# One weight load for two prompt tiles: projections of the third pass worked in the second, kept in DRAM, and the expert search by quarters

**Trace summary.** One profiled execution on the slowest core, in us unless ns is written; L12 is line 12 of the kernel. 1 busy time (PEld: TensorE's weight loads), 2 busy tenths in 40 slices (PEclk: granted clock), 3 DMA queues, 4 the chain that ended last, 5 costly groups with the idle time before them and its releaser, 6 DMA issues.

```text
span 1892.5 us, 20822 instructions
## 1 busy us (share of the span) xinstructions
PE 1469.2 (78%) x7541; PEld 704.7 (37%) x7541; DVE 1085.4 (57%) x2812; ACT 458.2 (24%) x1105; POOL 838.9 (44%) x776
## 2 busy tenths in 40 slices
PE   7989898987799767869778998678779765555554
PEld 7544565435633222433347433233433321111111
DVE  3422287047567554772577573763953579954554
ACT  1121422112111433340221115233330222221111
POOL 0000000006432487673445322675753457777774
PEclk9998877998899878889889998778979887778888
DMA  9984454769999999999999999799899979999996
GB/s 300 321 246 163 152 150 142 237 207 357 400 397 379 329 339 367 379 368 373 396 343 400 398 388 349 274 355 381 315 332 355 398 272 375 392 384 409 409 409 274
DMA packets 248789, 625.16 MB, mean 330 GB/s; under 512 B 17748, under 2 KB 55828, under 8 KB 248504
## 3 DMA queue, kind: packets, MB, share of 16 engines
q0 software_dynamic: 110736, 402.88, 56.1%
q1 hardware_dynamic: 137952, 220.96, 33.4%
HBM read 611.55 MB, written 12.23 MB: 330 GB/s over the span
## 4 chain that ended last, share of the span: by engine, by line
PE 45%; DVE 17%; POOL 15%; DMA 11%; issue 6%; ACT 4%; SPq 1%; DVEq 0%; ACTq 0%
PE bank L617 24%; POOL BIG L537 15%; PE bank L574 7%; DMA wbuf<-in_w_in_dram 6%; PE bank L680 6%; DMA BIG<-in_peer_v_dram,BIG 5%; DVE BIG L1355 5%; PE bank L657 3%; ACT BIG L1028 3%; DVE BIG L1597 1%; PE bank L905 1%; ACT L1028 1%; DVE BIG L1613 1%; PE bank L626 1%; DVE BIG L1625 1%
## 5 line engine op out<-in xcount | busy, mean ns | idle before, releaser
L537 POOL DMA_INDIRECT BIG<-in_peer_u_dram,BIG x384 | 428.6, 1116 | 800.0 <-DVEq L1751 458.4
L574 PE MATMUL bank<-BIG 64*64 64x512 f32 x3072 | 485.6, 750 | 253.8 <-DMA BIG<-in_peer_v_dram,BIG 187.0
L617 PE MATMUL bank<-wbuf,BIG 128*128 128x512 f32 x1152 | 523.6, 611 | 18.5 <-DMA wbuf<-in_w_in_dram 14.7
L1355 DVE CUSTOM_DVE_ANT_0 BIG<-BIG 128x1024 f32<-128x1024 f32 x384 | 458.3, 1222 | 93.2 <-DMA BIG<-in_peer_u_dram,BIG 91.5
L537 POOL DMA_INDIRECT BIG<-in_peer_v_dram,BIG x384 | 407.3, 1061 | 231.0 <-PE bank L574 127.6
L617 PEld LDWEIGHTS bank<-wbuf,BIG 128*128 128x128 f32 x1152 | 219.9, 195 | 317.0 <-issue 300.5
L574 PEld LDWEIGHTS bank<-BIG 64*64 64x64 f32 x3072 | 114.1, 153 | 569.3 <-issue 361.2
L1028 ACT ACTIVATE BIG<-bank 128x512 f32<-128x512 f32 (+5 forms) x231 | 118.1, 540 | 638.1 <-PE bank L617 295.9
L1028 ACT ACTIVATE BIG<-cst,small 128x64 f32<-128x64 f32 x384 | 112.0, 339 | 357.8 <-DVE small L1350 357.4
L680 PE MATMUL bank<-BIG,wbuf 128*128 128x128 f32 x1152 | 145.5, 292 | 35.0 <-DMA wbuf<-in_w_in_dram 23.4
L680 PEld LDWEIGHTS bank<-BIG,wbuf 128*128 128x128 f32 x1152 | 142.0, 207 | 45.1 <-issue 19.4
(11 more groups left out here) (161 smaller groups left out, 954.2 us busy)
## 6 DMA issues: line engine op xcount, KB each, us to landing
wbuf<-in_w_in_dram SPq DMA_DIRECT2D x108, 1024.0 KB, 10.3
wbuf<-in_w_ssm_br_dram SPq DMA_DIRECT2D x24, 1024.0 KB, 6.5
wbuf<-in_peer_wq_dram SPq DMA_DIRECT2D x24, 1024.0 KB, 13.7
wbuf<-in_w_attn_br_dram SPq DMA_DIRECT2D x12, 1024.0 KB, 11.8
wbuf<-in_w_out_dram SPq DMA_DIRECT2D x12, 1024.0 KB, 10.7
BIG<-in_state_ssm_dram SPq DMA_DIRECT2D x16, 512.0 KB, 7.0
out_s_ssm_dram<-BIG SPq DMA_DIRECT2D x16, 512.0 KB, 3.7
BIG<-in_peer_u_dram,BIG POOLq DMA_INDIRECT x384
```

The source lines that it names most:

```text
L537: pool.indirect_dma_start(slot, None, table, bass.IndirectOffsetOnAxis(ap=eidx[:, col:col + 1], axis=0)).then_inc(done, 16)
L574: last = mm(acc[i][64 * half:64 * half + 64, :], dg[rows, :], vslot[k][rows, 512 * half:512 * half + 512], start=False, stop=False, skip_g ...
L617: last = mm(dst[:, :], lhs[:, HALF * h + k, :], w[:, k, :], start=(first and h + k == 0), stop=(end and h == 1 and k == HALF - 1))
L1355: nc.vector.tensor_tensor_reduce(uslot[s], uslot[s], H[k // BLOCKS], 1.0, 0.0, ALU.mult, ALU.add, dots[k % 2][:, j:j + 1]).then_inc(dot_do ...
```

**Timings so far.**

- median of 3 runs (lowest, highest): 1888.95 us (1886.81, 1896.14)
- profiled execution, time and span: 1894.25 us, 1892.5 us
- TensorE, VectorE, GpSimd, ScalarE busy: 1469.2, 1085.4, 838.9, 458.2 us
- moved by DMA, mean rate: 625.16 MB, 330 GB/s
- gathers of rows (384 of `peer_u`, 384 of `peer_v`): 402.88 MB
- loads of `w_in`, 108 of 1 MB: 10.3 us each from issue to landing

**Computes.**

```python
def token_mixer(x, pos, past, w_in, ...):
    proj = jnp.einsum('bld,de->ble', x, w_in)          # 1024 -> 7012 columns
    q, k, v, qi, ki, wi, z, xbc_raw, dt_raw, gate_pre = jnp.split(proj, offs, axis=-1)
    ...                                                # rope, dsa_attend
    y_ssm, conv_new, ssm_new = ssm_branch(xbc_raw, z, dt_raw, conv_prev, ...)
    ya = attn @ w_attn_br;  ym = y_ssm @ w_ssm_br
    mixed = gates[:, :, 0] * ya + gates[:, :, 1] * ym
    return mixed @ w_out, ...
def peer(x, wq, keys1, keys2, u, v):                   # per block of tokens
    q = (xb @ wq).reshape(PEER_BLOCK, PEER_HEADS, PEER_QDIM)
    s1 = q[..., :half] . keys1;  s2 = q[..., half:] . keys2
    v1, i1 = lax.top_k(s1, 16);  v2, i2 = lax.top_k(s2, 16)
    top_s, top_i = lax.top_k(v1[..., :, None] + v2[..., None, :], 16)
    act = gelu(einsum('td,thkd->thk', xb, u[expert]))
    return einsum('thk,thkd->td', softmax(top_s) * act, v[expert])
h = layer_norm(DN_ALPHA * x + mix);  y = layer_norm(DN_ALPHA * h + peer(h))
```

**Change tried.** The second pass reads both prompt tiles and works each of the 18 weight tiles for both. The second tile's results go through two staging buffers into a DRAM tensor; the third pass reads them back and has no projection. `TICKS_AT` becomes a table per pass. In the expert search, the first two query products are each followed by their own scores and search part, and the limit rises earlier.

```diff
-TICKS_AT = dict(dt=(0,), z=(1, 0), gates=(1, 0), xbt=(2,), y=(2, 1), late=(2, 1), last=(2,))
+SHARED = CC // 4 + 12
+REST = dict(dt=(0,), late=(2, 1), last=(2,))
+TICKS_AT = (REST, dict(REST, z=(1, 0), gates=(1, 0)), dict(REST, conv=(2,), qkv=(2,)))
...
+        self.works = (1, 2, 0)[n]
...
+            def keep_other(k):                                     # sync
+                if 0 <= k < SHARED:
+                    sp.wait_ge(sb_drained, SR + tile_done(k))
+                    sp.dma_start(kept_tiles[:, 512 * k:512 * k + 512], stage[k % 2]).then_inc(kept_out[k % 2], 16)
...
-                for i in range(CONVS):
-                    load(wtile(w_in, O_XBC + 512 * i), (sb_filled, at["conv"][1] + i + 1))
+                for i in range(CONVS if q.works else 0):
+                    load(wtile(w_in, O_XBC + 512 * i), (sb_filled, at["conv"][1] + q.works * (i + 1)))
+                    if n == 1:
+                        keep_other(i - 2)
...
+                if n == 1:
+                    for k in range(2):
+                        sp.wait_ge(kept_out[k], 16 * (SHARED // 2))
+                    sp.dma_start(GX, kept_tiles[:, 512 * (SHARED - 4):512 * SHARED]).then_inc(gates_back, 16)
                 for j in range(4):
-                    load(wtile(a["peer_wq"][0], 512 * j), (sb_filled, at["wq"][1] + (1, 2, 5, 6)[j]))
+                    if n == 1 and j == 2:
+                        sp.wait_ge(h_ready, n + 1)
+                        sp.dma_start(passes[2].xraw[:, :, 3:3 + P], kept_tiles[:, 0:512 * CONVS].rearrange("p (c t) -> p c t", c=CC)).then_inc(raw_back, 16)
+                        sp.dma_start(qkv, kept_tiles[:, 512 * CONVS:512 * CONVS + 2048]).then_inc(qkv_back, 16)
+                    load(wtile(a["peer_wq"][0], 512 * j), (sb_filled, at["wq"][1] + (1, 3, 5, 6)[j]))
+                if n == 1:
+                    sp.wait_ge(sb_filled, before[n, "end"][1])
+                    sp.dma_start(Z, kept_tiles[:, 512 * (SHARED - 8):512 * (SHARED - 4)]).then_inc(z_back, 16)
...
                 for _ in range(4):                                 # tensor
-                    product(xT, sf, sbank)
+                    bufs = []
+                    for m, x in enumerate(xs_of(q)):
+                        sf.give(row_tile(sbank(), x, bufs=bufs, free=m == q.works - 1))
                     step("qkv")
...
                 for j in range(2):
                     product(xT, sf, sbank)
-                    step("wq")
-                scores((0, 1), vf, vbank)
+                    steps.at("wq")
+                    scores((j,), vf, vbank)
...
                 steps.at("late")
+                steps.limit = q.n * BLOCKS + PART
                 scores((2, 3), sf, sbank)
                 phase("end")
                 steps.at("late")
-                steps.limit = q.n * BLOCKS + PART
-                steps.at("late")
-                if q.n + 1 < TILES:
-                    x_to_T(passes[q.n + 1])
+                if q.first:
+                    x_to_T(passes[1])
...
+            def keep_other(k):                                     # scalar
+                if k >= 2:
+                    act.wait_ge(kept_out[k % 2], 16 * (k // 2))
+                src = bank()
+                sd.give(f(stage[k % 2], src[:, :]))
...
-                for _ in range(2):                                 # vector
-                    step("wq")
-                for quarter in range(2):
+                steps.at("wq")
+                for part in range(2):
                     src = bank()
-                    own(cp(sc[:, quarter * 512:(quarter + 1) * 512], src[:, :]), vd)
-                own.settle()
-                pick(q.n, 0, lambda: steps.at("late"))
-                steps.limit = q.n * BLOCKS + PART
-                pick(q.n, 1, lambda: steps.at("late"))
+                    own(cp(sc[:, part * 512:(part + 1) * 512], src[:, :]), vd)
+                    own.settle()
+                    rest = iter(("wq",) * (part == 0) + ("late",) * 4)
+                    pick(q.n, part, lambda: steps.at(next(rest)))
+                    steps.limit = q.n * BLOCKS + PART
```

More of the change, by code:

```diff
@@ L112, in __init__ @@
     def __init__(self, tick, limit, places):
-        self.tick, self.limit, self.places, self.n, self.seen = tick, limit, places, 0, []
+        self.tick, self.limit, self.places, self.n, self.seen, self.at_pass = tick, limit, places, 0, [], 0
     def run(self, times):
@@ L121, in at, with tick_places, fill_places @@
     def at(self, place):
-        share = self.places(place)
+        share = self.places(place, self.at_pass)
         self.run(share[self.seen.count(place) % len(share)])
         self.seen.append(place)
-def tick_places(place):
-    return TICKS_AT.get(place, (1,))
-def fill_places(place):
+def tick_places(place, n):
+    return TICKS_AT[n].get(place, (1,))
+def fill_places(place, n):
     return FILL_AT.get(place, (0,))
@@ L205, in build @@
         wbuf = [sb(f"wbuf{i}", HALF * 512)[:, :].rearrange("p (k n) -> p k n", k=HALF) for i in range(4)]
-        small = sb("small", 640)
+        small = sb("small", 672)
         LAY, CARRY, PEER = 18688, 3656, 2 * SLOTS * D
@@ L225, in build @@
         assert big[0] == LAY + CARRY
+        other_xT = stateT[:, 0:D].rearrange("p (k t) -> p k t", k=KC)
+        other_x = stateT[:, D:2 * D]
+        stage = [stateT[:, D + 512 * k:D + 512 * k + 512] for k in range(2)]
         uslot = [take(D) for _ in range(SLOTS)]
@@ L325, in build @@
         s8 = tiny(8)
-        dtr, dtv, dta, dtu, dtw, av = (tiny(SH) for _ in range(6))
+        dtr0, dtv, dta, dtu, dtw, av, dtr1 = (tiny(SH) for _ in range(7))
         acs, ex = tiny(2 * SH), tiny(3 * SH)
@@ L334, in build @@
         dots, gl, w8 = ([tiny(WB) for _ in range(2)] for _ in range(3))
+        kept_tiles = nc.dram_tensor("second_tile_kept", (P, SHARED * 512), F32, kind="Internal").ap()
         psum = [ctx.enter_context(nc.psum_tensor(f"bank{i}", [P, 512], F32)) for i in range(8)]
@@ L354, in build @@
         gates_ready = sem("gates_ready")
+        kept_out = [sem(f"kept_out{k}") for k in range(2)]
+        raw_back, qkv_back, z_back, gates_back = (sem(f"{s}_back") for s in ("raw", "qkv", "z", "gates"))
         seg_ready, seg_exp, mt_ready = sem("seg_ready"), sem("seg_exp"), sem("mt_ready")
@@ L375, in build @@
         for q in passes:
-            n, s, t = q.n, q.streams, q.t
+            n, s, t, w2 = q.n, q.streams, q.t, q.works
             ssd_v = 1 + G * 4 + G * (t > 0) + G * (t < 2) + 64 * s
             ssd_s = 5 + (33 if s else 4 * (t == 1))
-            for name, v, w in [("x", 0, 2), ("conv", 0, CONVS), ("rows", 3 * q.first, 0), ("dt", 0, 1), ("qkv", 0, 4),
-                               ("z", 0, 8 * (not q.first)), ("tails", 0, 6 * (t != 0)),
+            for name, v, w in [("x", 0, 2 * w2), ("conv", 0, CONVS * w2), ("rows", 3 * q.first, 0), ("dt", 0, w2), ("qkv", 0, 4 * w2),
+                               ("z", 0, 16 * (n == 1)), ("tails", 0, 6 * (t != 0)),
                                ("attention", 3 + KVH * 3, 2 + 5 * s + 3 * KVH), ("ya", 2, 0), ("ssd", ssd_v, ssd_s),
@@ L441, in store_new_rows, with tile_done @@
                     sp.dma_start(dst, qkv[:, o:o + n]).then_inc(kv_out[q.n], 16)
+            def tile_done(k):
+                name, j = ("conv", k) if k < CONVS else ("qkv", k - CONVS) if k < CONVS + 4 else ("z", k - CONVS - 4)
+                return before[1, name][1] + 2 * (j + 1)
+            def keep_other(k):
+                if 0 <= k < SHARED:
+                    sp.wait_ge(sb_drained, SR + tile_done(k))
+                    sp.dma_start(kept_tiles[:, 512 * k:512 * k + 512], stage[k % 2]).then_inc(kept_out[k % 2], 16)
             sp.dma_start(ident, a["table"][:, 0:P]).then_inc(const_in, 16)
@@ L456, in _ @@
                         sp.dma_start(cst[:, P:], a["table"][:, P:]).then_inc(const_in, 16)
-                for j in range(4):
-                    load(wtile(w_in, 512 * j), (sb_filled, at["qkv"][1] + j + 1))
+                for j in range(4 if q.works else 0):
+                    load(wtile(w_in, 512 * j), (sb_filled, at["qkv"][1] + q.works * (j + 1)))
+                    if n == 1:
+                        keep_other(CONVS + j - 2)
                 if q.first:
@@ L465, in _ @@
                     sp.dma_start(q.keys2[:, 1, :], a["peer_keys2"][0]).then_inc(keys_in, 16)
-                for j in range(8):
+                for j in range(8 if q.works else 0):
                     if q.first and j == 2:
@@ L471, in _ @@
                     load(wtile(w_in, O_Z + 512 * j if j < 4 else O_GATE + 512 * (j - 4)),
-                         (fill_done, j + 1) if q.first else (sb_filled, at["z"][1] + j + 1))
+                         (fill_done, j + 1) if q.first else (sb_filled, at["z"][1] + 2 * (j + 1)))
+                    if n == 1:
+                        keep_other(CONVS + 4 + j - 2)
                 for b in range(2):
```

(164 more changed lines are left out.)

**Estimate beforehand.** Gathers on the memory queues and TensorE's projections were taken as nearly balanced, the shared second projection as bound by TensorE. +95 - 21 - 30 - 15 - 8, about +20 us, gave 1908 us, range 1860 to 1945.

**After the run.** The changed kernel takes 1947.81 us (median of 10 runs, 1941.68 to 1954.33); the kernel before took 1890.32 us beside it. The ratio is 1.03, 95% interval 1.0276 to 1.0324: 57 us slower. The profiled executions differ by about as much (spans of 1948.4 and 1892.5 us).

A forecast was written before the change was run, and what follows sets the result against it.

The forecast's parts named there:

- memory and TensorE nearly balanced: Second and third passes' projections before the change: 391 and 393 GB/s, TensorE busy 175.40 of 191 and 172.47 of 186 us.
- the second projection's +95 us: Second pass's projection, working both tiles, becomes bound by TensorE: about 285 us in place of 191.
- the third pass's front: Projection emptied but with 24 expert steps, VectorE 155 us: 165 in place of 186, -21; a further -8 in the sum.
- the state stages: State stages of second and third passes: fewer expert steps lie in them, about -15 us each.
- the end: Behind the third pass's first norm: the earlier search takes some 15 us from a 60 us stretch.
- The saved transfers: About 28 MB less, some 70 us of queue time at 390 GB/s, not saved where the loads bind.
- the same gathers: Last 357 us of the kernel: the same gathers at 381 GB/s, so that stretch stays.
- The strongest way to the other side: Third pass's stages all follow the queues, 70 us of saved transfer return in full: about 1865 us; faster given 0.28.

**Why the prediction was right in its direction and too small in its size.**

**The main cause.** The kernel was forecast 20 us slower and became 57 us slower. The change moves 18 tiles of TensorE's work, about 127 us, from the third pass's projection into the second's, and TensorE already bounded that stretch: it was busy for 175.40 of 191 us and waited for weights for only 14.2 us. The forecast read a wait of 26.66 us there and called memory and TensorE nearly balanced; the 26.66 us were a load's time from issue to landing, and the longest wait of TensorE for weights was 4.0 us. The stretch became 303 us long, with TensorE busy for 302.67 us. Half of the second tile's matmuls left out, with all transfers kept, brought the stretch to 239 us and the kernel from 1947.81 to 1886.75 us, level with the kernel before. With the sharing undone and the reordered search kept the kernel took 1875.08 us, so the sharing, with the new places of the expert steps, costs about 73 us and the search gains about 16. The new places were not tried without the sharing.

**What failed.** The mechanism of the forecast, a second projection bound by TensorE, came. What failed is the size of its terms: the second projection's +95 us was +112, the third pass's front gave back 16 us and not 29, and the state stages 16 and not 30; the end gave 24 in place of 15.

**The saved transfers: right.** The forecast said that the 28 MB saved would not be saved where they bind. The total fell by 28.3 MB, but while TensorE was busy throughout, the queues fell from 391 to 266 GB/s. Over 303 us that leaves (391 - 266) x 303, 38 MB, of the former rate unused, more than was saved.

**The second pass's projection: +95 us forecast, +112 measured.** The forecast built the new length up from parts: 2 x 127 us of tiles, 23 us for 12 expert steps, and some 8 us of small work, about 285 us. The groups of TensorE by shape in that stretch after the change (x: matmuls; busy us, mean ns) show what the parts missed:

```profile
L660 PE MATMUL bank<-wbuf,BIG 128*128 128x512 f32 x384 | 168.8, 596 | 0.0
L730 PE MATMUL bank<-BIG,wbuf 128*128 128x128 f32 x768 | 90.2, 281 | 0.7 <-ACT BIG L1085 0.7
L615 PE MATMUL bank<-BIG 64*64 64x512 f32 x272 | 32.6, 600 | 0.0
L669 PE MATMUL bank<-BIG,cst 4*128 4x512 f32 x16 | 9.0, 639 | 0.0
```

A step is 16 of the matmuls of L615, so 272 are 17 steps in the stretch (there were as many before), 32.6 us and not 23. The tiles took 259.0 us (168.8 + 90.2) and not 254, and the bias rows of the gates alone, 9.0 us, are more than was left for all small work. The busy time of the stretch before needed no list of parts: 175.40 + 127 is 302.4, and 302.67 us was measured. That it fits so closely is partly luck: the bias rows of the second prompt tile, half of the 9.0 us, stand in neither term.

**The third pass's front: -29 us forecast (-21 for its projection, -8 around it), -16 measured.** The forecast named VectorE as the limit of the emptied projection and put 155 us of its work, 12 more steps among it, into 165 us. Here are VectorE's dot products of the expert steps in the front, two a step, before (907 to 1177 us) and after (1014 to 1268 us), by group (x count; busy us, mean ns):

```profile
L1355 DVE CUSTOM_DVE_ANT_0 BIG<-BIG 128x1024 f32<-128x1024 f32 x52 | 61.8, 1223 | 0.5 <-DMA BIG<-in_peer_u_dram,BIG 0.5
```

```profile
L1430 DVE CUSTOM_DVE_ANT_0 BIG<-BIG 128x1024 f32<-128x1024 f32 x76 | 90.3, 1221 | 4.5 <-DMA BIG<-in_peer_u_dram,BIG 4.3
```

There are 76 in place of 52, which is the 12 steps, and VectorE is busy for 204.20 of 254 us where it was busy for 173.66 of 270. The forecast had the growth of VectorE's work right: 173.66 us and 12 steps of 2.5 us are 203.7. What it had too small is the time in which VectorE stands idle: a front of 241 us (270 - 29) would have left 37 us, and 50 were measured. VectorE's longest waits in the front, and what GpSimd, which issues the gathers, waited for (us in total, times, longest):

```profile
DVE small L1425 <- ACT small L1085: 19.5, 15, 11.3
DVE BIG L1773 <- PE bank L1040: 8.8, 1, 8.8
DVE BIG L1430 <- DMA BIG<-in_peer_u_dram,BIG: 4.3, 4, 1.4
```

```profile
POOL BIG L578 <- DVE small L1430: 39.6, 12, 6.2
```

VectorE waited for ScalarE and for the first scores of the search, and little for gathers; the gathers waited 39.6 us for VectorE's dot products. TensorE's 127 us left, and the search, the filter and 12 more steps stayed, one after the other on VectorE. Three of four filter taps left out, 25 us of VectorE, took 20 us from the kernel (1927.52 us).

The 16 us are not all from the emptied projection. With the search change alone, the sharing undone, the front takes 262 us in that kernel's trace, 8 us less than 270, as the forecast had it for the search:

```profile
907.00:1169.00 262.00, 231.53 (x1144) 119.07 (x1144) 174.03 (x537) 62.90 (x133) 111.69 (x104) 0.96 1.03 397
```

If the search gives as much in the changed kernel, about 8 of the 21 us forecast for the emptied projection are left. A wait of TensorE in the same stretch, for a weight load queued behind the return of the kept results, came to 7.1 us and was not what bound it: with the return behind those loads the kernel took 1944.61 us, 3 us less.

**The state stages: -30 us forecast for fewer expert steps, -16 measured** (103 to 99 us in the second pass, 118 to 106 in the third). Both stages lost the same three steps, and VectorE's busy time in them fell by 7.3 and 7.5 us, half of the 15 us that the forecast took from each. Why one stage gave 4 us and the other 12 was not tried and stays open.

**The end: -15 us forecast for the earlier search, -24 measured** (415 to 391 us from the third pass's norm). The dot products in this stretch, before (1477 to 1892 us) and after (1557 to 1948 us):

```profile
L1355 DVE CUSTOM_DVE_ANT_0 BIG<-BIG 128x1024 f32<-128x1024 f32 x140 | 169.2, 1224 | 92.0 <-DMA BIG<-in_peer_u_dram,BIG 90.4
```

```profile
L1430 DVE CUSTOM_DVE_ANT_0 BIG<-BIG 128x1024 f32<-128x1024 f32 x128 | 155.0, 1224 | 87.8 <-DMA BIG<-in_peer_u_dram,BIG 86.2
```

Six steps fewer were left for it, and it moved less at the same rate: 415 us at 369 GB/s are 153.1 MB, 391 us at 367 GB/s are 143.5 MB, and the 9.6 MB between them are 26 us at that rate. The forecast that this stretch would keep the same gathers missed that. That the earlier search shortens it is not shown. The kernel with the search change alone and the sharing undone has this stretch at 424 us in its profiled execution, which took 1893.52 us, the longest of its four:

```profile
1467.00:1891.00 424.00, 260.46 (x1280) 68.11 (x1276) 266.95 (x658) 79.12 (x242) 294.50 (x274) 0.72 0.94 360
```

**The strongest way to the other side did not come.** It had the third pass's stages follow the queues and return the saved 70 us. The second projection followed TensorE instead, and the emptied front VectorE first, so that less came back than was lost. The terms forecast were +95, -29, -30 and -15, about +20; measured were +112, -16, -16 and -24, and 1 more in an attention stage: +57.

**What to carry to other kernels.**

Before a load is shared by doing two tiles' work behind it, read in that stretch how long the engine that uses the data waits for it: here 14 us, against 127 us of work moved in. Read it from the engine's waits: a load's time to landing in the chain is not the engine's wait. To size such a stretch, add the moved work to the busy time of the engine there, not to a list of the parts that come to mind. Where a stage is emptied of one engine's work, the next engine's serial work can set what is won: here 127 us of TensorE's work left the third pass's front, and 16 us came back. So look for a stage in which the engine of the moved work is idle.

**What the runs showed of the hardware that was not expected.**

A DMA can hold up the issue of the one behind it on the same queue. The return of the conv results, 1.5 MB in runs of 512 B, was issued at 1016.4 us; the issue that followed it took 14.98 us (start us, us, what), where the median issue of a weight load takes 0.37 us:

```profile
1017.17 14.98 SPq L548
```

With the return moved behind the query weights, the issue that followed it took 19.18 us. Whether the number of short runs does it was not tried apart; behind the return of z and three weight loads in a row, 1 MB each, an issue took 8.37 us in this kernel.

The same expert step took 1.88 us in the second pass's projection, where TensorE was never idle (granted clock 1.00, the 2.4 GHz level), and 3.73 us at one place in the emptied front of the third pass. Between 1125 and 1150 us there TensorE had waited for gathers five times (us in total, times, longest; then start us, us, what):

```profile
PE bank L615 <- DMA BIG<-in_peer_v_dram,BIG: 10.2, 5, 2.7
```

```profile
1148.52 3.73 PE bank L615 x16
```

```profile
500.00:640.00 140.00, 140.00 (x710) 83.08 (x709) 65.48 (x205) 20.78 (x49) 31.23 (x32) 1.00 0.77 274
1148.00:1153.00 5.00, 3.69 (x16) 0.81 (x16) 4.37 (x12) 2.50 (x6) 4.09 (x4) 0.51 1.03 420
```

The granted clock of the second window is 0.51, the 1.2 GHz level. The Trainium skill, "TensorE: Matmul & The Clock Gate", section "What's actually happening", says that the clock has these two levels and that the slower one is the default, from which activity releases it. The trace agrees: the step took 1.98 times as long (3.73 / 1.88).

The expert steps' matmuls in the whole front of the third pass, before (907 to 1177 us, granted clock 0.94) and after (1014 to 1268 us, 0.78):

```profile
L574 PE MATMUL bank<-BIG 64*64 64x512 f32 x400 | 53.8, 659 | 10.9 <-DMA BIG<-in_peer_v_dram,BIG 8.2 <-ACT BIG L1028 2.7
```

```profile
L615 PE MATMUL bank<-BIG 64*64 64x512 f32 x592 | 102.6, 813 | 81.0 <-DMA BIG<-in_peer_v_dram,BIG 49.9 <-ACT BIG L1085 30.5
```

One takes 813 ns on average in place of 659. Emptying that front of dense matmuls made the steps left in it dearer on TensorE, though with a quarter of VectorE's filter work kept its length fell from 254 to 232 us, so TensorE was not what it followed.
